# Stick-breaking prompt attention: the keep factors taken as one minus the weight on VectorE and GpSimd, the scan moved from PSUM into SBUF

## The edit

ScalarE takes one sigmoid of a unit, `take`. `keep` is `1 - take`, one multiply-add from SBUF to SBUF written straight into the unit's region of `left`: VectorE makes it for the even units, GpSimd for the odd ones. The scan then runs in place in that region, with the region as both of its tensor inputs, where before its inputs were the PSUM bank and a constant one spread over the width. The score bank is free after the sigmoid. All copies of turned weights out of PSUM go to ScalarE (before, VectorE made a third of them). GpSimd makes an odd unit's keep ahead of the two products of the pair before, or behind them when the region is still to be read by one of these.

```diff
         bias = sb("bias", [P, 2, H0])
-        one = sb("one", [P, 1])
 
...
         s_v = [sem(f"v_in{i}") for i in range(CHUNKS)]
-        s_z, s_take, s_keep, s_scan, s_a = (sem(n) for n in ("scored", "take", "keep", "scanned", "weighed"))
-        s_at, s_aT, s_av, s_o = sem("a_turned"), [sem("aT_by_act"), sem("aT_by_dve")], sem("pair_times_v"), sem("o_ready")
+        s_z, s_take, s_scan, s_a = (sem(n) for n in ("scored", "take", "scanned", "weighed"))
+        s_keep = [sem("keep_by_pool"), sem("keep_by_dve")]
+        s_at, s_aT, s_av, s_o = sem("a_turned"), sem("aT_ready"), sem("pair_times_v"), sem("o_ready")
         s_oo = [sem(f"o_stored{i}") for i in range(2)]
...
 
-        def by_dve(n):
-            return n % 2 == 0 and n // 2 % 3 < 2
-
-        def turned_out(eng, n):
-            done = sum(by_dve(i) for i in range(n + 1))
-            if by_dve(n):
-                eng.wait_ge(s_aT[1], done)
+        def by_pool(n):
+            return n % 2 == 1
+
+        def kept(eng, n):
+            done = (n + 1) // 2
+            if by_pool(n):
+                eng.wait_ge(s_keep[0], done)
             else:
-                eng.wait_ge(s_aT[0], n + 1 - done)
+                eng.wait_ge(s_keep[1], n + 1 - done)
+
+        def region_free(eng, n):
+            over = last_reader(n)
+            if over is not None:
+                eng.wait_ge(s_a, over + 1)
 
...
                 if n >= Z:
-                    pe.wait_ge(s_scan, n - Z + 1)
+                    pe.wait_ge(s_take, n - Z + 1)
                 lo, hi = keys(t, j)
...
                 if n >= 2:
-                    turned_out(pe, n - 2)
+                    pe.wait_ge(s_aT, n - 1)
                 for q in range(hi - lo):
...
                 half = pr * CHUNKS + t // KB
-                turned_out(pe, 2 * m)
-                turned_out(pe, 2 * m + 1)
+                pe.wait_ge(s_aT, 2 * m + 2)
                 if pr == 0 and j == 0 and t % KB == 0:
...
                                bias=bias[:, 0, h:h + 1]).then_inc(s_take, 1)
-                act.activation(p_z[n % Z][:, 0:w], p_z[n % Z][:, 0:w], ACT.Sigmoid, scale=-(HD ** -0.5),
-                               bias=bias[:, 1, h:h + 1]).then_inc(s_keep, 1)
 
...
                 act.activation(aT[:, n % A, 0:hi - lo, :], p_a[n % 2][:, 0:(hi - lo) * P].rearrange("p (q i) -> p q i", i=P),
-                               ACT.Copy).then_inc(s_aT[0], 1)
+                               ACT.Copy).then_inc(s_aT, 1)
 
...
                 for hh in range(2):
-                    if m >= LT and not by_dve(2 * (m - LT) + hh):
+                    if m >= LT:
                         turned(2 * (m - LT) + hh)
...
             dve.tensor_scalar(bias[:, 1, :], bias[:, 0, :], -1.0, None, ALU.mult).then_inc(s_cast, 1)
-            dve.wait_ge(s_set, 3)
+            dve.wait_ge(s_set, 2)
+
+            def keep(n):
+                pr, t, j, hh = units[n]
+                lo, hi = keys(t, j)
+                w = (hi - lo) * P
+                buf, at = left_of(t, lo)
+                dve.wait_ge(s_take, n + 1)
+                region_free(dve, n)
+                dve.tensor_scalar(buf[:, hh, at:at + w], take[:, n % A, 0:w], -1.0, 1.0, ALU.mult, ALU.add).then_inc(s_keep[1], 1)
 
...
                 buf, at = left_of(t, lo)
-                dve.wait_ge(s_keep, n + 1)
+                kept(dve, n)
                 if j > 0:
                     dve.wait_ge(s_scan, n - 1)
-                over = last_reader(n)
-                if over is not None:
-                    dve.wait_ge(s_a, over + 1)
-                dve.tensor_tensor_scan(buf[:, hh, at:at + w][:, ::-1], p_z[n % Z][:, 0:w][:, ::-1],
-                                       one[:, 0:1].to_broadcast([P, w]), buf[:, hh, at + w:at + w + 1],
-                                       ALU.mult, ALU.bypass).then_inc(s_scan, 1)
-
-            def turned(n):
-                pr, t, j, hh = units[n]
-                lo, hi = keys(t, j)
-                dve.wait_ge(s_at, n + 1)
-                if n >= A:
-                    dve.wait_ge(s_av, (n - A) // 2 + 1)
-                dve.tensor_copy(aT[:, n % A, 0:hi - lo, :],
-                                p_a[n % 2][:, 0:(hi - lo) * P].rearrange("p (q i) -> p q i", i=P)).then_inc(s_aT[1], 1)
+                there = buf[:, hh, at:at + w][:, ::-1]
+                dve.tensor_tensor_scan(there, there, there, buf[:, hh, at + w:at + w + 1], ALU.mult, ALU.bypass).then_inc(s_scan, 1)
 
...
                 for hh in range(2):
-                    if LT <= m < N // 2 + LT and by_dve(2 * (m - LT) + hh):
-                        turned(2 * (m - LT) + hh)
+                    if m < N // 2 and not by_pool(2 * m + hh):
+                        keep(2 * m + hh)
                 for hh in range(2):
...
         def _(pool):
-            pool.memset(one[:, :], 1.0).then_inc(s_set, 1)
             pool.memset(left[:, :, END:END + 1], 1.0).then_inc(s_set, 1)
             pool.memset(left_odd[:, :, 2 * CW_:2 * CW_ + 1], 1.0).then_inc(s_set, 1)
-            for n, (pr, t, j, hh) in enumerate(units):
+
+            def keep(n):
+                pr, t, j, hh = units[n]
+                lo, hi = keys(t, j)
+                w = (hi - lo) * P
+                buf, at = left_of(t, lo)
+                pool.wait_ge(s_take, n + 1)
+                region_free(pool, n)
+                pool.tensor_scalar(buf[:, hh, at:at + w], take[:, n % A, 0:w], -1.0, 1.0, ALU.mult, ALU.add).then_inc(s_keep[0], 1)
+
+            def weigh(n):
+                pr, t, j, hh = units[n]
                 lo, hi = keys(t, j)
...
                                    ALU.mult).then_inc(s_a, 1)
+
+            for m in range(N // 2 + 1):
+                late = m < N // 2 and (last_reader(2 * m + 1) or 0) >= 2 * (m - 1)
+                if m < N // 2 and not late:
+                    keep(2 * m + 1)
+                for hh in range(2):
+                    if m > 0:
+                        weigh(2 * (m - 1) + hh)
+                if late:
+                    keep(2 * m + 1)
```

## What the kernel has to compute

```python
def stick_breaking_block(q, k, v, bias, q_pos, k_pos):
    z = jnp.einsum('bqhd,bkhd->bhqk', q.astype(f32), k.astype(f32)) / math.sqrt(SB_HEAD_DIM)
    z = z + bias.astype(f32)[None, :, None, None]
    mask = k_pos[None, :] < q_pos[:, None]
    log_keep = jnp.where(mask, jax.nn.log_sigmoid(-z), 0.0)
    suffix = lax.cumsum(log_keep, axis=3, reverse=True) - log_keep
    a = jnp.where(mask, jnp.exp(jax.nn.log_sigmoid(z) + suffix), 0.0)
    return jnp.einsum('bhqk,bkhd->bqhd', a, v.astype(f32))
```

## The kernel as it stood

| what | before |
|---|---|
| median of 3 runs | 3113.25 us (3109.99 to 3114.04) |
| the profiled execution: its time, from first to last instruction (its span) | 3116.5 us |
| TensorE busy, share of the span | 2900.7 us, 93% |
| VectorE busy | 1579.3 us, 51% |
| ScalarE busy | 1204.9 us, 39% |
| GpSimd busy | 771.7 us, 25% |
| mean granted TensorE clock, share of the full one | 0.969 |

### Its profile

The page is one execution under the profiler, slowest core; times in us unless marked ns, Lnnn a source line. Parts: engine busy times, 40 slices in busy tenths (PEclk is TensorE's granted clock), DMA queues, the critical chain, the costliest instruction groups (busy, mean ns, idle before and its releaser), DMA issues. The chain is left out here.

```text
span 3116.5 us, 56439 instructions
## 1 busy us (share of the span) xinstructions
PE 2900.7 (93%) x21173; PEld 2496.3 (80%) x21173; DVE 1579.3 (51%) x2503; ACT 1204.9 (39%) x2961; POOL 771.7 (25%) x1153
## 2 busy tenths in 40 slices
PE   8999999979999989999699999999976999887999
PEld 6787899958878867755599999998966888775866
DVE  5562134058888954321356555561126777765252
ACT  6421111169999944422311212111224666653000
POOL 2330000046666632222000000000024665641020
PEclk9999999989999989999799999999988999998999
DMA  4443111182440157899511212212234556535233
GB/s 146 128 142 109 41 49 42 55 200 70 100 99 23 38 183 231 252 328 310 181 62 62 82 62 74 70 62 66 83 107 109 134 140 156 133 105 169 95 110 123
DMA packets 402586, 368.81 MB, mean 118 GB/s; under 512 B 83108, under 2 KB 326769, under 8 KB 397189
## 3 DMA queue, kind: packets, MB, share of 16 engines
q1 hardware_dynamic: 386489, 329.96, 35.8%
q0 software_dynamic: 10240, 33.56, 3.3%
q10 hardware_dynamic: 5616, 2.08, 0.4%
HBM read 250.86 MB, written 114.84 MB: 117 GB/s over the span
## 5 line engine op out<-in xcount | busy, mean ns | idle before, releaser
L1876 PE MATMUL D_ps_y<-D_xT_hi,D_w_hi 128*128 128x416 f32 x1280 | 453.5, 354 | 10.1 <-DVE D_xT_lo L2081 10.1
L1877 PE MATMUL D_ps_y<-D_xT_lo,D_w_hi 128*128 128x416 f32 x1280 | 449.5, 351 | 0.0
L1878 PE MATMUL D_ps_y<-D_xT_hi,D_w_lo 128*128 128x416 f32 x1280 | 449.0, 351 | 0.0
L1050 DVE TENSOR_TENSOR_SCAN B_left<-B_ps_z,B_left,B_one 128x512 f32<-128x512 f32 (+3 forms) x272 | 289.9, 1111 | 19.2 <-ACT B_ps_z L1011 16.9
L1098 POOL TENSOR_TENSOR B_a<-B_take,B_left 128x512 f32<-128x512 f32 (+3 forms) x272 | 256.1, 959 | 140.9 <-PE B_ps_a L963 81.3
L1876 PEld LDWEIGHTS D_ps_y<-D_xT_hi,D_w_hi 128*128 128x128 f32 x1280 | 240.8, 188 | 12.9 <-issue 10.2
L1878 PEld LDWEIGHTS D_ps_y<-D_xT_hi,D_w_lo 128*128 128x128 f32 x1280 | 240.9, 188 | 3.2
L1877 PEld LDWEIGHTS D_ps_y<-D_xT_lo,D_w_hi 128*128 128x128 f32 x1280 | 241.5, 189 | 2.0
L1009 ACT ACTIVATE B_take<-B_ps_z,B_bias 128x512 f32<-128x512 f32 (+3 forms) x320 | 209.0, 653 | 25.1 <-PE B_ps_z L953 18.0
L948 PE MATMUL B_ps_z<-B_qk 128*128 128x128 f32 (+3 forms) x928 | 192.1, 339 | 21.5 <-DVE B_bias L1036 20.8
L1011 ACT ACTIVATE B_ps_z<-B_ps_z,B_bias 128x512 f32<-128x512 f32 (+3 forms) x320 | 201.4, 630 | 0.0
(11 more groups left out here) (452 smaller groups left out, 6563.7 us busy)
## 6 DMA issues: line engine op xcount, KB each, us to landing
scratch_strips<-D_out SPq DMA_DIRECT2D x32, 1040.0 KB, 4.7
scratch_turned<-A_turned SPq DMA_DIRECT2D x64, 256.0 KB, 3.0
D_w_raw<-in_w_in_odd SPq DMA_DIRECT2D x32, 512.0 KB, 5.9
B_qk<-scratch_turned SPq DMA_DIRECT2D x30, 384.0 KB, 11.5
scratch_mixT<-A_gate SPq DMA_DIRECT2D x8, 1040.0 KB, 3.9
D_xT_lo<-scratch_xT SPq DMA_DIRECT2D x5, 1664.0 KB, 16.0
A_x<-in_x_prompt SPq DMA_DIRECT2D x16, 512.0 KB, 4.2
C_pg_held<-in_cache_k SPq DMA_DIRECT2D x32, 256.0 KB, 3.5
```

What stands on the lines that cost most here:

```text
L1050: dve.tensor_tensor_scan(buf[:, hh, at:at + w][:, ::-1], p_z[n % Z][:, 0:w][:, ::-1], one[:, 0:1].to_broadcast([P, w]), buf[:, hh, at + w: ...
L1876: pe.matmul(dst, w_hi[:, slot, k, :], xT_hi[:, k, cols], start=(k == 0), stop=False)
L1877: pe.matmul(dst, w_hi[:, slot, k, :], xT_lo[:, k, cols], start=False, stop=False)
L1878: mm = pe.matmul(dst, w_lo[:, slot, k, :], xT_hi[:, k, cols], start=False, stop=(k == KC - 1))
```

## Expected

VectorE and GpSimd taking turns were to bound the attention: scans 340, products 302, keeps 52 and 95, 789 us, plus about 10, against 460: 340 us more, so 3450 us, range 3370 to 3530.

## On the chip

Change in run time: +8.1%.

The changed kernel takes 3364.61 us (3361.62 to 3368.76, 4 runs) against 3113.64 us of the kernel before on the same chips: a ratio of 1.0806, 95% interval 1.0788 to 1.0823. It is 251 us slower.

A forecast was written before the change was run, and what follows sets the result against it.

The forecast's parts named there:

- The cause: Attention: a scan reading two SBUF tensors and GpSimd's operations shut each other out, so VectorE's and GpSimd's work adds up.
- one place in another stage: Stage E, 2338.92 us: two-SBUF-input VectorE operation took 0.93 us beside a GpSimd product; a wider one, GpSimd idle, 0.35 us.
- The sum: Attention takes VectorE's plus GpSimd's work, 789 us, and about 10 us to fill and drain, against 460: 340 us more.
- scans 340: Attention: VectorE keeps some 340 us of scans after losing its copies.
- products 302: Attention: GpSimd's products take 302 us, added whole to VectorE's scans.
- keeps 52 and 95: Attention: VectorE's 160 keeps about 52 us, GpSimd's 160 an estimated 95 us, bounded above by the product's 1093 ns.
- fill and drain 10: Attention: about 10 us to fill and drain, on top of 789 us of work.
- The other side: Attention: in-place scan runs beside GpSimd unblocked, TensorE's 455 us sets the stage, about 3100 us; faster 0.05, the same 0.03.

The follow-up runs named there:

- both edits: The changed kernel with the scan's second input in a PSUM bank (three score banks) and five buffers for the weights (one output buffer): 3107.75 us, 0.998 of the kernel before.

## Review

### Why the prediction had the cause right and the size wrong

The kernel got 251 us slower because the scan, moved from PSUM into SBUF with its region as both inputs, and GpSimd's operations shut each other out; with only the scan's unused second input moved to PSUM, 188 of the 251 us came back. The rest, some 60 us, was a ring of waits through the four buffers of the weights (`take`): a fifth buffer alone won 58 us, and beside the PSUM input it won 69 us (3176.33 to 3107.75 us). With both, nothing of the loss was left.

- *The cause.* The prediction said that a scan with two SBUF inputs and a GpSimd operation cannot run together, from one place in another stage where a small VectorE operation took 0.93 in place of some 0.3 us beside a GpSimd product. That held: the full scans went from 1268 to 1621 ns and the products from 1093 to 1458 ns, and both went back, to 1275 and 1094 ns, when the second input left SBUF. The Trainium skill, SBUF — State Buffer, "Who interferes with whom", has the rule for VectorE instructions with two SBUF inputs, and the trace agrees. It also says that whoever comes first keeps the other out for its whole instruction. The trace agrees in that the held-back operation always ended last, but it shows that such an operation does not need its whole duration after that.
- *The sum was too large.* The step that failed added the two engines' durations whole: scans 340, products 302, keeps 52 and 95, fill and drain 10, together 799 us for the attention. But about 0.2 us of a held-back operation are over by the time the other one ends: in the changed kernel a full product ended 0.89 us after the scan that held it back, though it takes 1.09 us alone, and a GpSimd keep 0.42 us after, though it takes 0.63 us alone. With the scan's move as the only change the attention took 556 us, 86 us under the sum of scans and products. With the keeps as well and a fifth buffer it took 646 us (from 652 to 1298 us), so that the keeps brought 90 in place of 147 us; fill and drain lie within these stretches. The one place that the prediction read had shown it already: there the operation ended 0.12 us after the product, though one of its width takes 0.31 to 0.32 us undisturbed later in that stage.
- *A term was missing.* The prediction looked only at the work of the two engines, not at the order in which they hand over, and put the waits between them at nothing. In the changed kernel GpSimd's keep comes right behind the product that frees the buffer for the weights which this keep needs. So GpSimd waits 0.87 us for a sigmoid, the keep starts late, and VectorE idles up to 0.5 us before 141 of the 160 odd scans: 56 us in all. 646 + 57 makes the 703 us that the attention took.
- *How near it came.* For the attention the two errors, 153 us too much and 57 us too little, left 96 us too much. The forecast for the whole kernel came out 85 us too high, since the median rose by 251 us where the attention of the profiled execution grew by some 245, and the base and the total had been rounded. That it missed its range, which began at 3370 us, by only 5 us is luck: without the ring the kernel took 3307.0 us, 63 us under the range.
- *The other side.* The forecast's strongest way to the contrary was that without blocking the added work fits and TensorE sets the time, about 3100 us. With the blocking of the scan taken away and a fifth buffer the kernel took 3107.75 us, with TensorE busy 449 of 455 us. So its price was right for a kernel with both edits; with the blocking alone removed the ring still cost 63 us over the kernel before.

VectorE's own keeps, from SBUF to SBUF with one input, and GpSimd's products shut each other out too, so the prediction was right to put them into the sum: in the kernel with both edits a full keep took 0.40 to 0.43 us with GpSimd idle, and up to 1.35 us when it began beside a product. How many of the 90 us are due to that is left open; no run took it away alone.

### What to carry to other kernels

Before an operand of VectorE moves from PSUM to SBUF, count its SBUF inputs and look at what GpSimd does at that time: between two kernels with five buffers, a second SBUF input turned 450 us of parallel work into 646 us of work in turns. An operand whose values are not used counts too. When two engines shut each other out, their busy times cannot show it, since a blocked instruction counts as busy: with five buffers VectorE was busy 98% and GpSimd 97% of the time, and TensorE 77%, while with the unused input in PSUM as well the same work kept them busy 433 and 401 us of 455. The sign is the mean duration of an unchanged shape. And when work is put right behind the instruction that frees the buffer of its own input, count the buffers: one more was worth 58 us.

### What the runs showed of the hardware

- A full scan takes 1268 ns from PSUM and 1268 to 1275 ns in place in SBUF with a PSUM second input; in place with both inputs in SBUF, begun with GpSimd idle, it takes 1.25 to 1.29 us. Where its inputs lie costs nothing by itself.
- An operation that is held back ends a fixed time after the one that holds it back, wherever in it it began. In the changed kernel, at full width: VectorE's keep 0.28 to 0.29 us after GpSimd's product (0.40 to 0.43 us alone), GpSimd's keep 0.41 to 0.42 us after VectorE's scan (0.62 us alone), a product 0.88 to 0.89 us after a scan (1.09 us alone), a scan 1.08 us after a product (1.25 to 1.28 us alone).
- At full width GpSimd's one-input multiply-add takes 634 ns and its two-input product 1093 ns; the forecast had bounded the first only by the second.
- TensorE's granted clock, a mean over its two levels of 2.4 GHz (1.00) and 1.2 GHz (0.50), was 1.00 in the attention before from 700 to 1050 us, and 0.86 to 0.93 in the changed kernel's slices from 700 to 1300 us, where TensorE stood waiting for part of the time (its transposes waited 164 us for ScalarE's copies). It was 0.95 to 0.98 with five buffers and 1.00 in the kernel with both edits. In the changed kernel its transposes took 300 in place of 274 ns meanwhile. That cost little if anything: of VectorE's and GpSimd's waits only one, of 6.0 us at the end, was for TensorE, and of ScalarE's 21 us.
